# The opening of a one-core hybrid decoder layer: turns of nothing, six turns of x in a row, and a new order of the first products

## The chip, the cores and the metric

One core of a Trainium2 chip runs the whole layer. The metric is device time of one execution in microseconds, the median of several executions. TensorE (PE) does the matrix products and the 128x128 transposes ("turns"), VectorE (DVE), ScalarE (ACT) and GpSimd (POOL) the elementwise work; SyncE (SP) issues the large loads.

## The reference, cut to what matters

The reference is one layer of a decoder trunk on 512 tokens of width 1024, all float32. What the opening of the kernel computes is this part:

```python
mod = jax.nn.silu(c) @ w_ada[l] + b_ada[l]
sh1, sc1, gt1, sh2, sc2, gt2 = [m[:, None, :] for m in jnp.split(mod, N_MOD, axis=-1)]
h = rms_norm(x, g_norm_mix[l]) * (1.0 + sc1) + sh1
proj = h @ w_in[l]
```

The columns of proj then feed a gated recurrence and three groups of dilated attention; an output projection, a second conditioned norm, an up projection with a short convolution, a down projection and a last norm follow. None of that is touched by the change.

## The kernel before, in words

**Products in three passes.** Each float32 operand is split into a high part (rounded, written by a copy) and a low part (what is left, written by a subtraction). A product is three matmuls: high x high, low weight x high activation, high weight x low activation (lines 1320 to 1325). The weights come in units of 256 columns; for each unit ACT writes `w_hi` and POOL writes `w_lo`.

**The conditioning.** The first 2048 columns of mod (shift and scale of the first norm) are made on DVE, in four pairs of 512 columns (`pair_sums(j)`, line 1767): for eight row blocks k, acc += ada[j][:, k] * silu(c)[k], each step waiting for the one before. The result, `part`, is still to be summed over the partitions: `first_modulation(j)` on PE (line 1299) does it with four matmuls against a column of ones. Below these are called the ones of pair j. `modulated(j)` on DVE (line 1789) turns their result into the scale `a1` and the shift `mod` of two blocks of 128 features. `pair_sums(j)` holds `modulated(j-1)` after its first step (j = 1) or its second (j = 2, 3), lines 1784 and 1785.

**The normalised input.** ACT squares x, POOL takes the root, ACT and DVE write `xn_in`. PE turns it, eight feature blocks k with four turns each (`transposed_x(k)`, line 1307). Turned blocks 2 to 5 are copied out of PSUM by ACT (`kept_x`, line 921), since their banks are wanted for products; blocks 0, 1, 6, 7 stay. `first_h(j)` on ACT (line 901) writes, for the two blocks of pair j, `h_hi` and then `h_tmp` (the whole value) with the scale and shift of the pair. `low_h(k)` makes `h_lo`: on POOL (line 754) for k = 1 to 5, on DVE (line 1797) for k = 0, 6, 7.

**The growing products.** Units 0 and 1 of w_in are multiplied as h comes: `growing_products(j, u)` (line 1565) adds the two blocks of pair j to the two output tiles of unit u, 12 matmuls with 512 columns. For each block it takes high x high, low weight x high, then waits for `h_lo` and takes high x low. The weights of both units come in four shares of 512 columns each (`high_share` on ACT, `low_share` on POOL, lines 926 and 784).

**The order of the work.** It is written out by hand, one list per engine; an engine does its list in order and waits on semaphores. PE's list around the change is lines 1591 to 1608: the rows of small vectors, turns of blocks 0 to 3, ones of pair 0, turns of blocks 4 and 5, ten turns whose result nobody reads, products (0, 0), turns of blocks 6 and 7, ones of pair 1, products (0, 1), products (1, 0), ones of pair 2, products (1, 1), (2, 0), ones of pair 3, products (2, 1), (3, 0), (3, 1). After that unit 2 and all later units follow. ACT's list is lines 932 to 952, DVE's 1809 to 1829, POOL's 781 to 802. SP issues the loads of x, then of ada and of the weight shares in turn (lines 580 to 608) and waits for nothing but free places and, before unit 2, for the ones of pair 1 (line 607). PSUM banks are planned ahead in `plan_banks` (line 114): the turns of block 2 and the products ("g", 0, 0) share bank 0, one after the other.

Of the kernel before, what the change touches and what calls it, by code (L numbers as in the profile page):

```python
# [29 lines left out]
P = 128  # L30
D = 1024
S = 512
KT = D // P
# [191 lines left out]
def layer_kernel(nc, x, c, w_ada, b_ada, g_norm_mix, w_in, lb_logits, g_hg_norm, w_branch_a, w_branch_b, w_out,  # L225
                 g_norm_ffn, w_up, conv_w, conv_b, w_down, g_final, out):
    with ExitStack() as ctx:
# [3 lines left out]
        def at(name, kb, shape, dt=F32):  # L231
            return nc.alloc_sbuf_tensor_at(name, shape, dt, offset=BASE + int(kb * KB))
# [13 lines left out]
        xn_in = at("xn_in", 16, [P, TT, D])  # L246
# [94 lines left out]
        def small(name, cols, rows=P, dt=F32):  # L341
            nonlocal off
            t = at(name, off, [rows, cols], dt)
            off += -(-cols * 4 // 32) * 32 / KB
            return t

        ident = small("ident", P)
# [108 lines left out]
        def claim(eng, name):  # L456

            b, n = BANKS[name]
            if n:
                eng.wait_ge(free[b], n)  # L460
            return bank[b]

        def filled(ins, name):
            ins.then_inc(full[BANKS[name][0]], 1)

        def ready(eng, name):

            b, n = BANKS[name]
            eng.wait_ge(full[b], n + 1)
            return bank[b]  # L470

        def release(ins, name):

            ins.then_inc(free[BANKS[name][0]], 1)
# [394 lines left out]
        def _(act):  # L869
# [29 lines left out]
            b = ready(act, "cT")  # L899
            act.activation(csig[:, :], b[:, 0:KT], ACT.Sigmoid).then_inc(csig_done, 1)  # L900
            def first_h(j):

                act.wait_ge(mod1_done, j + 1)
                evacuated(act, ("mod1", j))
                for k in (2 * j, 2 * j + 1):
                    if k >= 4:
                        act.wait_ge(h_lo_done[k - 4], 1)
                    src = x_turned[:, k - 2, :] if 2 <= k < 6 else ready(act, ("xT", 0, k))[:, :]
                    if 2 <= k < 6:
                        evacuated(act, ("xT", 0, k))  # L910

                    def scaled(dst):
                        return act.activation(dst, src, ACT.Identity, scale=a1[:, k:k + 1], bias=mod[:, k:k + 1])

                    scaled(h_hi[:, k, :]).then_inc(h_hi_done, 1)
                    if 2 <= k < 6:
                        scaled(h_part(k)).then_inc(h_tmp_done, 1)
                    else:
                        release(scaled(h_part(k)), ("xT", 0, k))

            def kept_x(k):

                b = ready(act, ("xT", 0, k))
                release(act.activation(x_turned[:, k - 2, :], b[:, :], ACT.Copy), ("xT", 0, k))

            def high_share(j, u):

                cols = slice(512 * j, 512 * j + 512)
                act.activation(whi[u][:, cols], raw[u][:, cols],
                               ACT.Copy).then_inc(hi_share if j < KT // 2 - 1 else hi_done, 1)  # L930
# [9 lines left out]
            for j in range(KT // 2):  # L940
                act.wait_ge(share_in[j], 16 * 2)
                high_share(j, 0)
                high_share(j, 1)
                if j == 0:
                    kept_x(2)
                    kept_x(3)
                first_h(j)
                if j == 0:
                    kept_x(4)
                    kept_x(5)  # L950
                    act.wait_ge(lbd_done, 1)
                    act.activation(lb[:, :], lbd[:, :], ACT.Sigmoid).then_inc(lb_done, 1)

# [276 lines left out]
            i = STEPS - 1  # L1230
# [40 lines left out]
        def _(pe):  # L1271
            def mm(o, lhsT, rhs, start=True, stop=True, **kw):
                return pe.matmul(o, lhsT, rhs, start=start, stop=stop, **kw)  # L1273

            def transpose(o, i):
                return pe.transpose(o, i, ident[0:i.shape[0], 0:i.shape[0]])  # L1276
# [4 lines left out]
            b = claim(pe, "cT")  # L1281
            filled(transpose(b[:, 0:KT], c_rows[:, :]), "cT")

            def vector_rows():

                pe.wait_ge(vec_in, 16 * 7)
                b = claim(pe, "vec")
                transpose(b[:, 0:N_VEC], vec_rows[:, :])
                filled(transpose(b[:, N_VEC:N_VEC + 88], conv_rows[:, :]), "vec")
# [17 lines left out]
            def transposed_x(k):  # L1307
                b = claim(pe, ("xT", 0, k))
                if k == 0:
                    pe.wait_ge(xn_done[0], TT - 1)  # L1310
                    pe.wait_ge(xn_done[1], 1)
                for t in range(TT):
                    ins = transpose(b[:, t * P:(t + 1) * P], xn_in[:, t, k * P:(k + 1) * P])
                filled(ins, ("xT", 0, k))
# [250 lines left out]
            def growing_products(j, u):  # L1565

                if j < KT // 2 - 1:
                    pe.wait_ge(lo_share, 2 * j + u + 1)
                else:
                    pe.wait_ge(lo_done, u + 1)  # L1570
                parts = [w[u][:, :].rearrange("p (k c) -> p k c", c=256) for w in (whi, wlo)]
                if j == 0:
                    for t in range(2):
                        claim(pe, ("g", u, t))

                def both_tiles(k, w, a, stop):
                    for t in range(2):
                        o = bank[BANKS["g", u, t][0]]
                        ins = mm(o[:, :], w[:, k, t * P:(t + 1) * P], a[:, k, :], k == 0 and w is parts[0] and a is h_hi, stop,
                                 skip_group_check=True)  # L1580
                        if stop:
                            filled(ins, ("g", u, t))

                for k in (2 * j, 2 * j + 1):
                    pe.wait_ge(h_hi_done, k + 1)
                    both_tiles(k, parts[0], h_hi, False)
                    both_tiles(k, parts[1], h_hi, False)
                    pe.wait_ge(h_lo_done[k], 1)
                    both_tiles(k, parts[0], h_lo, k == KT - 1)

            vector_rows()
            for k in range(4):
                transposed_x(k)
            for j in range(KT // 2):
                first_modulation(j)
                if j:
                    growing_products(j - 1, 1)
                if j == 0:
                    for k in (4, 5):
                        transposed_x(k)  # L1600
                    b = claim(pe, ("g", 0, 0))
                    for i in range(10):
                        transpose(b[:, 0:P], xn_in[:, 0, 0:P])
                growing_products(j, 0)
                if j == 0:
                    for k in (6, 7):
                        transposed_x(k)
            growing_products(KT // 2 - 1, 1)
            for u in range(U_UP):
                if u >= 2:  # L1610
# [123 lines left out]
        def _(dve):  # L1734
            n_chain = [0]

            def link(ins):
                n_chain[0] += 1
                ins.then_inc(dchain, 1)
                dve.wait_ge(dchain, n_chain[0])  # L1740
# [3 lines left out]
            b = ready(dve, "cT")  # L1744
# [22 lines left out]
            def pair_sums(j):  # L1767

                acc = bank[6][:, :]
                if j:  # L1770
                    dve.wait_ge(pair_done, j)
                if j >= 2:
                    ready(dve, ("mod1", j - 2))
                for k in range(KT):
                    if k % 4 == 0:
                        dve.wait_ge(landings[2 * j + k // 4], 16 * 2)
                    sc = csilu[:, k:k + 1]
                    if k == 0:
                        link(ts(acc, ada[j][:, k, :], sc, None, ALU.mult))
                    elif k < KT - 1:  # L1780
                        link(stt(acc, ada[j][:, k, :], sc, acc, ALU.mult, ALU.add))  # L1781
                    else:
                        stt(part[:, j % 2, :], ada[j][:, k, :], sc, acc, ALU.mult, ALU.add).then_inc(pair_done, 1)
                    if j and k == (0 if j == 1 else 1):
                        modulated(j - 1)
                    if j == 1 and k == 3:
                        low_h(0)

            def modulated(j):

                b = ready(dve, ("mod1", j))
                cols = slice(2 * j, 2 * j + 2)
                link(tt(b[:, 2:4], b[:, 2:4], vec[:, G_MIX + 2 * j:G_MIX + 2 * j + 2], ALU.mult))
                tt(a1[:, cols], b[:, 2:4], weighted_bias[:, cols], ALU.add).then_inc(mod1_done, 1)
                release(tt(mod[:, cols], b[:, 0:2], vec[:, B_ADA + 2 * j:B_ADA + 2 * j + 2], ALU.add), ("mod1", j))
# [13 lines left out]
            b = ready(dve, "vec")  # L1809
# [562 lines left out]
            i = STEPS - 1  # L2372
# [72 lines left out]
```

## Time and profile before

| what | us |
|---|---|
| median of 3 runs (lowest to highest) | 920.46 (920.33 to 920.59) |
| the profiled execution, its own time | 920.37 |
| span of its trace, first to last instruction | 918.6 |
| PE busy | 893.9 (97%) |
| DVE, ACT, POOL busy | 585.6, 394.0, 441.9 |

Times in the rows are microseconds from the start of the span. A row of a timeline gives start, length, engine, line, operation, what it writes and reads, shape and number of instructions merged into it, and in brackets how long the engine stood idle just before and what ended that. Matmuls are pipelined: the length of one holds some 0.2 us in which the next already runs, so that the pace is read from starts.

### The profile page before, as it was taken

What the parts mean: (1) busy time and instruction counts of PE and PEld (TensorE: products, weight loads), DVE (VectorE), ACT (ScalarE), POOL (GpSimd) and SP (SyncE); (2) the same over time, 40 slices, a digit from 0 to 9 for tenths busy, and PEclk for the clock granted to TensorE, in tenths of its full rate; (3) what the DMA queues carried; (4) which work ended last, traced back from release to release, by engine and by line L of the source; (5) the groups of instructions that cost most, each with busy time, mean ns of one, the idle gap of its engine ahead of it and who ended that gap; (6) DMA issues with size and microseconds to landing.
All of it is one profiled execution on the core that took longest, in us unless ns stands there. A gap on an engine that the chain in (4) does not pass through costs nothing.

```text
span 918.6 us, 11808 instructions
## 1 busy us (share of the span) xinstructions
PE 893.9 (97%) x4388; PEld 755.3 (82%) x4388; DVE 585.6 (64%) x833; ACT 394.0 (43%) x518; POOL 441.9 (48%) x374
## 2 busy tenths in 40 slices
PE   3999999999999999999999999999999999999996
PEld 3888898988888888888888888888888888888884
DVE  4846668684558978975634527555444455576997
ACT  5634435252425233353322336544444444443534
POOL 2689535253424433444544445865555656541005
PEclk9999999999999999999999999999999999999998
DMA  9932221212252858344535132344443333445552
GB/s 312 297 127 92 92 92 47 92 46 92 90 181 96 274 166 275 111 138 144 172 129 206 61 130 100 94 136 137 137 137 137 130 126 109 137 147 192 199 179 96
DMA packets 99207, 129.93 MB, mean 141 GB/s; under 512 B 2718, under 2 KB 84826, under 8 KB 99166
## 3 DMA queue, kind: packets, MB, share of 16 engines
q1 hardware_dynamic: 98936, 129.28, 42.2%
q8 instruction: 28, 0.46, 0.2%
q10 hardware_dynamic: 230, 0.08, 0.0%
q14 instruction: 13, 0.11, 0.0%
HBM read 127.23 MB, written 2.13 MB: 141 GB/s over the span
## 4 chain that ended last, share of the span: by engine, by line
PE 40%; issue 30%; POOL 24%; DVE 4%; DMA 1%; ACT 1%; POOLq 0%; SPq 0%; DVEq 0%; ACTq 0%
PE bank L1273 39%; POOL w_lo L777 21%; DVE sl_lo L2312 1%; DMA x_in<-in_x_dram 1%; POOL xg L844 1%; POOL masks L713 1%; POOL masks L750 1%; PE bank L1276 1%; DVE bank L1781 1%; DMA sl_raw<-in_w_down_dram 0%; DVE sl_raw L2305 0%; POOL masks L748 0%; DVE xn_ffn L2182 0%; DVE mix_lo L2320 0%; DVE h_tmp2a L1836 0%
## 5 line engine op out<-in xcount | busy, mean ns | idle before, releaser
L777 POOL TENSOR_TENSOR w_lo<-w_raw,w_hi 128x512 fp32r<-128x512 f32 x248 | 358.2, 1475 | 347.6 <-ACT w_hi L873 343.1
L1273 PE MATMUL bank<-h_hi,w_hi 128*128 128x512 f32 (+1 forms) x880 | 339.5, 389 | 0.1
L1273 PE MATMUL bank<-h_lo,w_hi 128*128 128x512 f32 (+1 forms) x880 | 336.9, 386 | 0.0
L1273 PE MATMUL bank<-h_hi,w_lo 128*128 128x512 f32 (+1 forms) x880 | 260.9, 385 | 0.0
L1273 PEld LDWEIGHTS bank<-h_hi,w_lo 128*128 128x128 f32 x880 | 165.3, 188 | 33.2
L1273 PEld LDWEIGHTS bank<-h_lo,w_hi 128*128 128x128 f32 x880 | 165.1, 188 | 33.3 <-POOL h_lo L758 0.9
L1273 PEld LDWEIGHTS bank<-h_hi,w_hi 128*128 128x128 f32 x880 | 165.1, 188 | 32.9 <-POOL h_lo L764 0.3
L873 ACT ACTIVATE w_hi<-w_raw 128x2048 fp32r<-128x2048 f32 x61 | 116.7, 1913 | 170.4 <-PE bank L1273 170.2
L1273 PE MATMUL bank<-sl_hi,mix_hi 128*128 128x512 f32 x110 | 42.9, 390 | 0.0
L1273 PE MATMUL bank<-sl_hi,mix_lo 128*128 128x512 f32 x110 | 42.8, 389 | 0.0
L1273 PE MATMUL bank<-sl_lo,mix_hi 128*128 128x512 f32 x110 | 42.8, 389 | 0.0
L1204 ACT ACTIVATE sl_hi<-sl_raw 128x1536 fp32r<-128x1536 f32 (+1 forms) x22 | 28.0, 1273 | 30.5 <-DVE sl_raw L2303 15.4
L1168 ACT ACTIVATE gated_up<-bank,convc 128x512 f32<-128x512 f32 x22 | 15.9, 774 | 57.8 <-PE bank L1273 57.8
L2253 DVE TENSOR_TENSOR dn_raw<-dn_raw 128x1024 f32<-128x1024 f32 x11 | 17.2, 1560 | 36.3 <-DMA dn_raw<-in_w_down_dram 36.3
L2242 DVE SCALAR_TENSOR_TENSOR gated_up<-bank,convc,gated_up 128x511 f32<-128x511 f32 x22 | 16.4, 745 | 37.5 <-ACT gated_up L1168 37.5
L844 POOL TENSOR_TENSOR xg<-x,gf_row 128x512 f32<-128x512 f32 x6 | 7.7, 1290 | 67.4 <-DVE sl_lo L2312 67.2
L2261 DVE TENSOR_TENSOR gated_up<-gated_up,bank 128x512 f32<-128x512 f32 x22 | 15.0, 687 | 39.0 <-PE bank L1273 39.0
L827 POOL TENSOR_TENSOR dn_lo<-dn_raw,dn_hi 128x512 fp32r<-128x512 f32 x22 | 27.9, 1290 | 17.2 <-ACT dn_hi L1182 17.1
L2312 DVE TENSOR_TENSOR sl_lo<-sl_raw,sl_hi 128x1536 fp32r<-128x1536 f32 (+1 forms) x22 | 32.7, 1490 | 1.4 <-ACT sl_hi L1204 1.4
L1758 DVE SCALAR_TENSOR_TENSOR part<-ada,csilu,part 128x256 f32<-128x256 f32 x48 | 30.1, 627 | 0.0
L1038 ACT ACTIVATE prob<-prob,nmax 128x128 f32<-128x128 f32 (+1 forms) x48 | 20.0, 417 | 22.5 <-DVE nmax L2036 22.4
L1273 PE MATMUL bank<-w_hi,m_hi 128*128 128x512 f32 x64 | 25.1, 392 | 0.2 <-POOL w_lo L777 0.2
(289 smaller groups left out, 1393.3 us busy)
## 6 DMA issues: line engine op xcount, KB each, us to landing
w_raw<-in_w_in_dram SPq DMA_DIRECT2D x32, 1024.0 KB, 5.1
w_raw<-in_w_up_dram SPq DMA_DIRECT2D x22, 1024.0 KB, 5.1
ada<-in_w_ada_dram SPq DMA_DIRECT2D x16, 1024.0 KB, 5.4
dn_raw<-in_w_down_dram SPq DMA_DIRECT2D x11, 1024.0 KB, 4.8
sl_raw<-in_w_down_dram SPq DMA_DIRECT2D x22, 512.0 KB, 3.8
ada<-in_w_ada_dram SPq DMA_DIRECT2D x16, 512.0 KB, 8.7
w_raw<-in_w_out_dram SPq DMA_DIRECT2D x4, 1024.0 KB, 5.0
sl_raw<-in_w_down_dram SPq DMA_DIRECT2D x11, 256.0 KB, 4.3
```

Source lines behind the costliest of these rows:

```text
L777: ins = pool.tensor_tensor(wlo[slot][:, cols], raw[slot][:, cols], whi[slot][:, cols].bitcast(F32), ALU.subtract)
L827: ins = pool.tensor_tensor(dn_lo[:, b, :], dn_raw[:, 512 * (b + 1):512 * (b + 2)], dn_hi[:, b, :].bitcast(F32), ALU.subtract)
L844: pool.tensor_tensor(xg[:, t, cols], x1[:, t, cols], gf_row[:, cols], ALU.mult).then_inc(xg_done, 1)
L873: act.activation(whi[slot][:, :], raw[slot][:, :], ACT.Copy).then_inc(hi_done, 1)
L1038: ins = act.activation(prob[:, hh, at_:at_ + n], prob[:, hh, at_:at_ + n], ACT.Exp, scale=SCALE, bias=nmax[:, col:col + 1], accum_out=ssum ...
L1168: act.activation(gated_up[:, t, :], bank[bk][:, :], ACT.Identity, scale=CW[:, bass.ds(2 * i + (2 * FT + t), 1)], bias=CW[:, bass.ds(2 * i ...
L1204: act.activation(sl_hi[s_][:, 0:q, :], sl_raw[s_][:, 0:q, :], ACT.Copy).then_inc(slhi_done, 1)
L1273: return pe.matmul(o, lhsT, rhs, start=start, stop=stop, **kw)
L1758: ins = stt(dst, unit[:, k, :], sc, dst, ALU.mult, ALU.add)
L2242: stt(tt_, bank[bk][:, 0:S - 1], CW[:, bass.ds(2 * i + (FT + t), 1)], tt_, ALU.mult, ALU.add).then_inc(tap_done, 1)
L2253: tt(blocks[:, 1:3, :], blocks[:, 1:3, :], blocks[:, ::-3, :], ALU.subtract).then_inc(dn_diff, 1)
L2312: tt(sl_lo[s_][:, 0:q, :], sl_raw[s_][:, 0:q, :], sl_hi[s_][:, 0:q, :].bitcast(F32), ALU.subtract).then_inc(sllo_done, 1)
```

## The change

TensorE: 26 turns of the identity matrix, read by nobody, are put between the small vectors and the turns of x. Turns of blocks 4 and 5 move ahead of the ones of pair 0. The ten unread turns of x become six of the identity. Products (0, 1) move ahead of the ones of pair 1. Within each `growing_products` the four high-activation matmuls of both blocks come first, then the low-activation ones of both. ScalarE: the copies of blocks 4 and 5 move ahead of `first_h(0)`. VectorE: `modulated(0)` moves ahead of the first step of `pair_sums(1)`, `low_h(0)` from after its fourth step to after its second.

```diff
@@
                 if j == 0:
-                    kept_x(2)
-                    kept_x(3)
+                    for k in range(2, 6):
+                        kept_x(k)
                 first_h(j)
                 if j == 0:
-                    kept_x(4)
-                    kept_x(5)
                     act.wait_ge(lbd_done, 1)
@@
                     pe.wait_ge(h_hi_done, k + 1)
                     both_tiles(k, parts[0], h_hi, False)
                     both_tiles(k, parts[1], h_hi, False)
+                for k in (2 * j, 2 * j + 1):
                     pe.wait_ge(h_lo_done[k], 1)
                     both_tiles(k, parts[0], h_lo, k == KT - 1)
 
+            def unread_turns(name, n):
+
+                b = claim(pe, name)
+                for i in range(n):
+                    transpose(b[:, 0:P], ident[:, :])
+
             vector_rows()
-            for k in range(4):
+            unread_turns(("xT", 0, 2), 26)
+            for k in range(6):
                 transposed_x(k)
-            for j in range(KT // 2):
+            first_modulation(0)
+            unread_turns(("g", 0, 0), 6)
+            growing_products(0, 0)
+            for k in (6, 7):
+                transposed_x(k)
+            growing_products(0, 1)
+            first_modulation(1)
+            growing_products(1, 0)
+            for j in range(2, KT // 2):
                 first_modulation(j)
-                if j:
-                    growing_products(j - 1, 1)
-                if j == 0:
-                    for k in (4, 5):
-                        transposed_x(k)
-                    b = claim(pe, ("g", 0, 0))
-                    for i in range(10):
-                        transpose(b[:, 0:P], xn_in[:, 0, 0:P])
+                growing_products(j - 1, 1)
                 growing_products(j, 0)
-                if j == 0:
-                    for k in (6, 7):
-                        transposed_x(k)
             growing_products(KT // 2 - 1, 1)
@@
                 if j:
                     dve.wait_ge(pair_done, j)
+                if j == 1:
+                    modulated(0)
                 if j >= 2:
                     ready(dve, ("mod1", j - 2))
...
-                    if j and k == (0 if j == 1 else 1):
+                    if j > 1 and k == 1:
                         modulated(j - 1)
-                    if j == 1 and k == 3:
+                    if j == 1 and k == 1:
                         low_h(0)
```

## Rows read from the trace of the kernel before

**Rows 1.** The page, part 1: busy time, share of the span, instructions.
```profile
PE 893.9 (97%) x4388; PEld 755.3 (82%) x4388; DVE 585.6 (64%) x833; ACT 394.0 (43%) x518; POOL 441.9 (48%) x374
```

**Rows 2.** PE alone in stretches from 51 to 909 us: length, PE busy.
```profile
sum 858.00, PE 857.15; mean PE 171.43
```

**Rows 3.** Timeline of PE, opening, unit 2, and the last product.
```profile
9.64 0.35 PE L1276 MATMUL bank<-ident,conv_rows 88*128 88x88 f32 x1
15.64 3.68 PE L1276 MATMUL bank<-ident,xn_in 128*128 128x128 f32 x16 [5.65 <-ACT xn_in L939]
19.46 1.84 PE L1273 MATMUL bank<-ones,part 128*128 128x1 f32 x8
21.16 3.99 PE L1276 MATMUL bank<-ident,xn_in 128*128 128x128 f32 x18
24.89 0.72 PE L1273 MATMUL bank<-h_hi,w_hi 128*128 128x512 f32 x2
...
27.75 1.03 PE L1276 MATMUL bank<-ident,xn_in 128*128 128x128 f32 x8
28.62 0.95 PE L1273 MATMUL bank<-ones,part 128*128 128x1 f32 x8
29.43 0.71 PE L1273 MATMUL bank<-h_hi,w_hi 128*128 128x512 f32 x2
...
41.89 0.95 PE L1273 MATMUL bank<-ones,part 128*128 128x1 f32 x8
...
50.99 0.39 PE L1273 MATMUL bank<-h_hi,w_hi 128*128 128x512 f32 x1
...
58.24 3.79 PE L1273 MATMUL bank<-h_hi,w_lo 128*128 128x512 f32 x16
...
909.39 0.39 PE L1273 MATMUL bank<-sl_hi,mix_lo 128*128 128x512 f32 x1
```

**Rows 4.** Granted clock: stretch, its length, PE busy, then PEclk.
```profile
22.00:23.00 1.00, 1.00 (x7) 1.00 1.11 350
```

**Rows 5.** All engines at the end (PE, PEld, DVE, ACT, POOL), then PEclk.
```profile
912.00:912.50 0.50, 0.00 (x0) 0.00 (x0) 0.50 (x1) 0.50 (x1) 0.50 (x1) 0.91 0.00 0
912.50:913.00 0.50, 0.00 (x0) 0.00 (x0) 0.19 (x1) 0.50 (x2) 0.24 (x1) 0.50 0.00 0
```

**Rows 6.** Timeline of DVE, the pair sums and what lies between them.
```profile
18.57 0.75 DVE L1783 SCALAR_TENSOR_TENSOR part<-ada,csilu,bank 128x512 f32<-128x512 f32 x1
20.36 0.75 DVE L1779 TENSOR_SCALAR bank<-ada,csilu 128x512 f32<-128x512 f32 x1 [1.05 <-DMA ada<-in_w_ada_dram]
21.41 0.17 DVE L1793 TENSOR_TENSOR bank<-bank,vec 128x2 f32<-128x2 f32 x1 [0.29 <-PE bank L1273]
...
27.09 0.75 DVE L1783 SCALAR_TENSOR_TENSOR part<-ada,csilu,bank 128x512 f32<-128x512 f32 x1
...
29.68 0.17 DVE L1793 TENSOR_TENSOR bank<-bank,vec 128x2 f32<-128x2 f32 x1 [0.26 <-PE bank L1273]
...
30.02 3.91 DVE L1781 SCALAR_TENSOR_TENSOR bank<-ada,csilu,bank 128x512 f32<-128x512 f32 x5
...
38.44 2.34 DVE L1781 SCALAR_TENSOR_TENSOR bank<-ada,csilu,bank 128x512 f32<-128x512 f32 x3 [0.22 <-DMA ada<-in_w_ada_dram]
40.81 0.75 DVE L1783 SCALAR_TENSOR_TENSOR part<-ada,csilu,bank 128x512 f32<-128x512 f32 x1
```

**Rows 7.** Timeline of ACT: weight share 0, first h, copies of turned blocks.
```profile
17.27 1.15 ACT L929 ACTIVATE w_hi<-w_raw 128x512 fp32r<-128x512 f32 x2 [1.68 <-DMA w_raw<-in_w_in_dram]
...
21.92 0.78 ACT L913 ACTIVATE h_hi<-bank,mod,a 128x512 fp32r<-128x512 f32 x1 [1.97 <-DVE mod L1795]
...
24.58 1.09 ACT L924 ACTIVATE x_turned<-bank 128x512 f32<-128x512 f32 x2
```

**Rows 8.** Timeline of POOL: the low parts of h and of unit 2.
```profile
24.85 1.30 POOL L758 TENSOR_TENSOR h_lo<-h_tmp,h_hi 128x512 fp32r<-128x512 f32 x1 [4.38 <-ACT h_tmp L913]
...
48.18 5.05 POOL L777 TENSOR_TENSOR w_lo<-w_raw,w_hi 128x512 fp32r<-128x512 f32 x4 [4.47 <-DVE w_hi L1827]
```

## The prediction, as it was made

> **What bounds the kernel now.** I read the page's busy shares first: PE is busy 97% of the span [rows 1]. Then PE by stretches: from 51 to 909 us it stands idle 0.85 of 858 us [rows 2]. So nothing after the opening has room, and whatever moves the first product of unit 2, at 50.99 [rows 3], moves the end by as much. Everything the change touches lies before that product. The profiled execution took 920.37 us (span 918.6 and 1.8 around it), 0.09 below the median; I make the sum against it. A measurement of this kernel can tell about 0.2%, 1.84 us, from no change.
>
> Inside the opening PE looks busy from 15.64 on, but two things lie under that. First, its pace. The 18 turns (8 of x, 10 unread) from 21.16 to 24.89 took 3.73/18 = 0.207 us each, the 8 turns from 27.75 to 28.62 took 0.109, and a group of ones 1.70 and 0.81 [rows 3]: exactly the half, so 1.2 GHz up to about 24.9 and 2.4 after. The granted clock column says 1.00 in that stretch already [rows 4]; I go by the pace. Before the rise PE had done 9.2 us of turns and ones, and the first products were at full pace. At the other end the column does show the fall, between 912.0 and 912.5 [rows 5], some 2.6 us after the last product ended at 909.8 [rows 3].
>
> Second, DVE. Its pair sums run back to back at (3.91-0.76)/4 = 0.79 us a step, and from 18.57 to the end of pair 3 at 41.56 it waited only 1.05 (for ada), 0.29, 0.26 (for the ones) and 0.22 (for ada) [rows 6]. PE takes the ones of pair 3 at 41.89, 0.33 after DVE delivered, and needs 9.10 us from there to unit 2 [rows 3]. Most of that is three groups of 12 products of (3.79-0.39)/15 = 0.227 [rows 3], 8.2 us, and the ones. So the opening is a race: PE's list and DVE's list meet at each group of ones, and the end is the last pair's sum plus 9.1 us.
>
> **The change, part by part.**
>
> *26 unread turns.* They can start when the vector rows are done, at 10.0. At the half pace of 0.213 (1.70/8, the group of ones has the same pace as the turns) they take 5.5 us and end at 15.5, before x is there at 15.64 [rows 3]. They lie wholly in PE's idle time; if they ended late, x would wait for the rest. What they buy is the clock. I take it as up when x comes, since nothing but turns and ones stood before the rise in the old trace.
>
> *Six turns of x.* 24 x 0.109 = 2.6 us, done at 18.3, against 24 x 0.213 = 5.1, done at 20.8, at the half pace. Pair 0's sum is ready at 18.57+0.75 = 19.32 in both cases [rows 6], so PE has 1.1 us to spare at the full pace.
>
> *Ones of pair 0.* They start at 19.43 as before (19.46 less the weight load). At the full pace their result reaches DVE 1.17 us after that: pair 1's ones started loading at 28.51 and DVE went on at 29.68 [rows 3, 6]. So 20.60, where before it was 21.41.
>
> *`modulated(0)` ahead of the first step.* Before, that step ran at 20.36 while DVE waited for the ones; now it comes after them. DVE gains nothing here: from 20.36 to the end of pair 1 at 27.09+0.75 = 27.84 it took 7.48 us, of which 0.29 was waiting [rows 6]. The same 7.19 us from 20.60, and some 0.14 of wait for `h_tmp` of block 0, which `low_h(0)` now meets earlier, give 27.93. That is 0.1 late.
>
> *First h, four copies in a row.* ACT goes on 0.51 after DVE's first small step (21.92 against 21.41 [rows 6, 7]), so at 21.11 instead of 21.92. The four copies start when the weight share is split, at 18.45, and cost 0.5 each by the pitch of the two at 24.58 [rows 7]; they end at 20.5, before ACT is wanted. They would matter at the half pace, where block 5 is turned only at 20.8.
>
> *Six unread turns, products (0, 0).* Six turns, 0.65, fit in the pause. The first product follows `h_hi` at 21.11+0.78 = 21.9, so 3.0 us earlier than 24.89. But the last four of the twelve need POOL's low part of block 1. POOL started it 2.93 after the first h (24.85 against 21.92) and took 1.30 [rows 7, 8], so it is ready at 25.35, and products (0, 0) end at 25.35+0.45 = 25.8. High parts first keeps PE fed until 24.6; without that order PE would stand earlier, not longer.
>
> *Products (0, 1) ahead of the ones of pair 1.* 25.8 + 0.87 (turns of blocks 6, 7) + 2.72 = 29.4. Only then come the ones of pair 1, though their sum is there at 27.93. Before they ran at 28.62 [rows 3]. So 0.81 late: DVE, which reaches its wait at 29.5, gets them at 30.49 instead of 29.68 and waits 1.0 instead of 0.26. Who waits behind it: the rest of pair 2's sum, and ACT's `first_h(1)`, due at 31.0 instead of 30.19. PE has nothing left to cover that (products (0, 1) are used up) and stands some 1.5 us before products (1, 0).
>
> *From there to the end.* From 29.68 to the end of pair 3's sum at 41.56 DVE took 11.88, 0.22 of it the wait for ada, which a later DVE does not meet. 30.49 + 11.66 = 42.15, 0.6 later than 41.56. PE is there at 42.4, held by the low part of block 5 that follows the late `first_h(2)`. Ones at 42.5, and 9.1 us on: unit 2 starts at 51.6 instead of 50.99.
>
> *Queues.* No load is moved. SP's only wait in the stretch is for the ones of pair 1, ahead of unit 2's load; they come at 30.4, and SP was still issuing shares then. The high part of unit 2 comes 0.8 later on DVE, so its low part ends near 54 instead of 53.2; PE wants it at 58.24 [rows 3, 8], some 4 us of cover.
>
> *Sum.* 3.0 us gained at the first product; 1.9 of it left when products (0, 0) end, at 25.8 where 24.89 + 12 x 0.227 gave 27.7 before, since POOL's low part holds the last four; and all of it spent at the ones of pair 1, which come 0.81 later than before. Total +0.6: 920.37 + 0.6 = 921.0. Bounds: if the ones of pair 1 came in time, DVE would save its 0.26 and 0.22 waits and the sum would be -0.4, 920.0; some 0.5 of scatter in the small waits below that, 919.5. Above, the clock.
>
> **A rule against it.** The trace's rise at 24.9 followed turns and ones alone [rows 3]. The Trainium skill, "TensorE: Matmul & The Clock Gate", section "Part 4: PE-mode transpose", says the opposite: that the full clock does not engage for transposes, since they do not count as busy in the same way. By that rule the 26 turns buy nothing, and the kernel goes as the second rival below; on the rise the trace disagrees with it.
>
> **The rivals.**
>
> *1. The start counts in full.* If PE's list alone sets the end, the 3.0 us at the first product stay: 917.4. For it: PE is never idle long in the rows. Against it: DVE's four waits sum to 1.8, and it delivers pair 3 only 0.33 before PE takes it. Chance 0.06.
>
> *2. Turns do not raise the clock* (slower). Place: the turns at 15.64. They end at 20.8, the ones of pair 0 take 1.70, and DVE gets them 1.95 after their start (21.41 less 19.46), at 22.7: 2.1 later than in my sum. First h at 23.2, POOL's low part at 27.45, products (0, 1) end at 31.5, DVE goes on at 32.5 instead of 29.68. With the 0.22 that is +2.65, 923.0, if the products are at full pace at once, and about +3.6 if (0, 0) runs at the half pace. I take 923.5. It decides when x's turns go at 0.21. Against it the old rise at 24.9 [rows 3]; for it, that the granted clock column holds no event that confirms a rise there [rows 4]. Chance 0.08.
>
> *3. The clock is up and falls again* (slower). Place: from 18.3 to 21.9 PE has only the ones and six turns. At the end of the kernel it fell 2.6 us after the last product; the longest whole pause here is 1.1. If it falls, the 12 products of (0, 0) go at 0.45 each. Back by 25.4 it costs nothing, since POOL's low part is the limit; back only at 27.3 the group ends at 27.2, the ones of pair 1 reach DVE at 31.9, pair 3's sum is done at 31.9 + 11.66 = 43.6, and the sum is +2.0, 922.4. Chance 0.12 for the late return.
>
> *4. The late ones cost nothing*, 920.0 as worked out, if PE's list is some 0.9 shorter than I count. Chance 0.06.
>
> **The numbers.** Forecast 0.68, rivals 0.06, 0.08, 0.12, 0.06. Faster by over 0.2%: rival 1, 0.06. Slower: rivals 2 and 3, 0.20. Within: 0.74. The range runs from the lower bound, 919.5, to past rival 3, 923.0; rival 1 and most of rival 2 are left out.
>
> **What would show it.** Turns of x 0.109 apart from 15.64; first product near 21.9; products (0, 0) broken before the last four with POOL's low part named; ones of pair 1 near 29.4; DVE idle about 1.0 before `modulated(1)` and PE idle about 1.5 before products (1, 0); pair 3's sum at about 42.2; unit 2 at about 51.6. Turns 0.21 apart, or products 0.45 apart after 21.9, would put it on rival 2 or 3. Unit 2 before 50 would prove me wrong about DVE.

## The result, and the profile after

The changed kernel takes 921.75 us in the median (921.06 to 922.33, 20 runs), the kernel before 920.4 (919.55 to 921.47, 20 runs): a ratio of 1.0015, interval 1.0008 to 1.0021. It is slower by 1.35 us, a small loss that the interval separates from nothing, and below the 0.2% that the prediction took as the limit. Forecast were 921.0 and "within 0.2%"; 921.75 lies about halfway from there to rival 3's 922.4. The profiled execution took 922.01 (span 920.3).

The page, part 1, of the kernel after:

```profile
PE 896.9 (97%) x4410; PEld 757.4 (82%) x4410; DVE 583.6 (63%) x833; ACT 393.8 (43%) x518; POOL 442.3 (48%) x374
```

Beside [rows 1], PE has 22 instructions more (26 + 6 - 10) and 3.0 us more to do. The timeline of PE in the opening of the kernel after, columns as in [rows 3]; line 1274 is the turns, line 1271 everything else:

```profile
10.48 5.75 PE L1274 MATMUL bank<-ident 128*128 128x128 f32 x26
16.03 2.86 PE L1274 MATMUL bank<-ident,xn_in 128*128 128x128 f32 x24
19.61 1.02 PE L1271 MATMUL bank<-ones,part 128*128 128x1 f32 x8 [0.72 <-DVE part L1789]
20.50 0.85 PE L1274 MATMUL bank<-ident 128*128 128x128 f32 x6
22.18 0.70 PE L1271 MATMUL bank<-h_hi,w_hi 128*128 128x512 f32 x2 [0.82 <-ACT h_hi L913]
...
25.53 0.73 PE L1271 MATMUL bank<-h_lo,w_hi 128*128 128x512 f32 x2 [0.44 <-POOL h_lo L758]
26.09 1.03 PE L1274 MATMUL bank<-ident,xn_in 128*128 128x128 f32 x8
...
29.71 0.95 PE L1271 MATMUL bank<-ones,part 128*128 128x1 f32 x8
32.24 0.70 PE L1271 MATMUL bank<-h_hi,w_hi 128*128 128x512 f32 x2 [1.58 <-ACT h_hi L913]
32.78 0.65 PE L1271 MATMUL bank<-h_hi,w_lo 128*128 128x512 f32 x2
33.56 1.22 PE L1271 MATMUL bank<-h_hi,w_hi 128*128 128x512 f32 x2
34.58 1.05 PE L1271 MATMUL bank<-h_hi,w_lo 128*128 128x512 f32 x2
35.44 1.66 PE L1271 MATMUL bank<-h_lo,w_hi 128*128 128x512 f32 x4
36.93 0.95 PE L1271 MATMUL bank<-ones,part 128*128 128x1 f32 x8
...
43.49 0.95 PE L1271 MATMUL bank<-ones,part 128*128 128x1 f32 x8
...
52.55 0.39 PE L1271 MATMUL bank<-h_hi,w_hi 128*128 128x512 f32 x1
```

The 26 unread turns run at (16.03 - 10.48)/26 = 0.213 us each and fill the wait for x; the turns of x then go at (2.86 - 0.2)/24 = 0.11. The first product starts at 22.18 where it was 24.89. At the end of the rows unit 2 starts at 52.55 where it was 50.99 [rows 3]. So 2.7 us were gained at the first product, and at unit 2 the kernel is 1.56 late. The timeline of DVE in the same stretch shows where they meet (columns as in [rows 6]):

```profile
18.72 0.75 DVE L1789 SCALAR_TENSOR_TENSOR part<-ada,csilu,bank 128x512 f32<-128x512 f32 x1
20.75 0.17 DVE L1799 TENSOR_TENSOR bank<-bank,vec 128x2 f32<-128x2 f32 x1 [1.28 <-PE bank L1271]
...
27.39 0.75 DVE L1789 SCALAR_TENSOR_TENSOR part<-ada,csilu,bank 128x512 f32<-128x512 f32 x1
...
30.77 0.17 DVE L1799 TENSOR_TENSOR bank<-bank,vec 128x2 f32<-128x2 f32 x1 [1.05 <-PE bank L1271]
...
37.98 0.17 DVE L1799 TENSOR_TENSOR bank<-bank,vec 128x2 f32<-128x2 f32 x1 [0.59 <-PE bank L1271]
...
42.28 0.75 DVE L1789 SCALAR_TENSOR_TENSOR part<-ada,csilu,bank 128x512 f32<-128x512 f32 x1
```

Pair 0's last step starts 0.15 later than before (18.72 against 18.57 [rows 6]) because x came later in this execution; from that step to unit 2 it is 33.83 us, before 32.42, so 1.41 is the change's own in this pair of profiled executions. That distance is used below for every kernel, since it leaves the arrival of x out; it is read from one execution each. DVE has a wait of 1.05 for the ones of pair 1, and then one of 0.59, for the ones of pair 2, that the kernel before did not have. Behind the second lies the clock. Stretches of the kernel after (columns: from and to, length, PE, PEld, DVE, ACT, POOL busy, PEclk, DMA share, GB/s):

```profile
30.00:32.00 2.00, 0.66 (x6) 0.57 (x6) 1.16 (x5) 0.72 (x1) 1.10 (x1) 1.00 1.10 348
32.00:34.00 2.00, 1.63 (x5) 1.11 (x6) 1.93 (x3) 2.00 (x4) 1.05 (x1) 0.81 1.11 349
34.00:36.00 2.00, 2.00 (x6) 1.52 (x6) 1.89 (x4) 0.80 (x3) 1.51 (x2) 0.50 1.10 347
36.00:38.00 2.00, 2.00 (x13) 1.78 (x12) 1.37 (x3) 0.56 (x2) 1.88 (x2) 0.84 1.11 349
...
51.00:909.00 858.00, 857.10 (x4213) 724.36 (x4212) 547.33 (x771) 360.90 (x465) 416.81 (x341) 1.00 0.40 132
```

PE was busy 0.66 of 2 us from 30 to 32; the granted clock then falls within 32 to 34 (2 x 0.81 us is 1.24 at the full level and 0.76 at the half, so at some 33.2), stands at 1.2 GHz from 34 to 36, and is back within 36 to 38. The PE rows show the same in the pace: pairs of products 0.54 apart at 32.24 and 1.02 apart at 33.56. From 51 to 909 us PE stands idle 0.90, where it was 0.85 [rows 2]. The span is 1.7 longer and 1.56 of that is there at unit 2, so nearly the whole loss is in the opening.

### The profile page after: what moved, and what is told of

Its sections match the earlier page's. It is cut to its first block, busy times and chain, and to the rows that moved or that the text cites. A ratio compares the mean times of both kernels' runs of the same rounds, so it can differ in the third digit from the quotient of the medians.

```text
span 920.3 us, 11852 instructions
## 1 busy us (share of the span) xinstructions
PE 896.9 (97%) x4410; PEld 757.4 (82%) x4410; DVE 583.6 (63%) x833; ACT 393.8 (43%) x518; POOL 442.3 (48%) x374
## 4 chain that ended last, share of the span: by engine, by line
PE 39%; issue 30%; POOL 24%; DVE 4%; ACT 1%; DMA 1%; POOLq 0%; SPq 0%; DVEq 0%; ACTq 0%
PE bank L1271 39%; POOL w_lo L777 21%; DVE sl_lo L2318 1%; DMA x_in<-in_x_dram 1%; POOL xg L844 1%; POOL masks L713 1%; POOL masks L750 1%; DVE bank L1787 1%; ACT h_hi L913 0%; ACT h_tmp L913 0%; DMA sl_raw<-in_w_down_dram 0%; DVE sl_raw L2311 0%; DVE xn_ffn L2188 0%; POOL masks L748 0%; PE bank L1274 0%
## 5 line engine op out<-in xcount | busy, mean ns | idle before, releaser
L1271 PEld LDWEIGHTS bank<-h_hi,w_lo 128*128 128x128 f32 x880 | 165.6, 188 | 33.2
L1202 ACT ACTIVATE sl_hi<-sl_raw 128x1536 fp32r<-128x1536 f32 (+1 forms) x22 | 28.0, 1274 | 30.0 <-DVE sl_raw L2309 15.2
```

Of the source, the lines that this page charges most:

```text
L1202: act.activation(sl_hi[s_][:, 0:q, :], sl_raw[s_][:, 0:q, :], ACT.Copy).then_inc(slhi_done, 1)
```

## The experiments

The theory (A): the ones of pair 1 come late behind products (0, 1), and the pause that this makes before products (1, 0) lets the clock fall as well. Its rivals blame the clock alone, or some other part of the change (the unread turns, the order of the parts of h, the moved DVE steps). Each kernel stands beside runs of the kernel before on the same chip.

**Ones of pair 1 back ahead of products (0, 1)**, all else as in the change.

```diff
-            growing_products(0, 1)
             first_modulation(1)
+            growing_products(0, 1)
             growing_products(1, 0)
```

> The changed kernel with the ones of pair 1 put back ahead of products (0, 1). Theory A (the late ones of pair 1 are what costs): PE stands some 1.3 us after the turns of blocks 6 and 7 until pair 1's sum is there at 28.14, the ones reach DVE near 29.4 (30.77 in the changed kernel), DVE waits for them no more, pair 3's sum ends near 41.6 (43.03), unit 2 starts near 51.0 (52.55), and the time is about 920.4, that of the kernel before. Rival B (the ones cost nothing; the loss is the half clock near 33 to 36.6 alone): the clock falls in the new pause instead, or PE gives back in front of the ones what it saved behind them, and the time stays within 0.4 of 921.75.

920.86 against 920.5, ratio 1.0006 (0.9997 to 1.0015): no loss clear of the noise is left. The upper end of the interval is the change's own 1.0015; against the change itself the medians differ by 0.89 us, and the longest of these eleven, 921.30, is shorter than 18 of the change's 20. The timeline of PE in this kernel (columns here and below as in [rows 3]):

```profile
23.72 1.22 PE L1271 MATMUL bank<-h_hi,w_hi 128*128 128x512 f32 x2
...
28.59 1.02 PE L1271 MATMUL bank<-ones,part 128*128 128x1 f32 x8 [0.54 <-DVE part L1789]
...
51.32 0.39 PE L1271 MATMUL bank<-h_hi,w_hi 128*128 128x512 f32 x1
```

The timeline of DVE in it:

```profile
19.02 0.75 DVE L1789 SCALAR_TENSOR_TENSOR part<-ada,csilu,bank 128x512 f32<-128x512 f32 x1
...
30.06 0.17 DVE L1799 TENSOR_TENSOR bank<-bank,vec 128x2 f32<-128x2 f32 x1
...
38.85 2.34 DVE L1787 SCALAR_TENSOR_TENSOR bank<-ada,csilu,bank 128x512 f32<-128x512 f32 x3 [0.26 <-DMA ada<-in_w_ada_dram]
```

One stretch of it, with the granted clock behind the busy times:

```profile
24.00:26.00 2.00, 2.00 (x5) 1.54 (x6) 1.93 (x3) 0.43 (x2) 1.28 (x1) 0.50 1.10 347
```

PE now waits for DVE at the ones of pair 1 and DVE no longer waits for PE. Pair 0's step is at 19.02 here, so unit 2 comes 32.30 after it, 0.12 less than before. The clock fell in this execution too, but ten microseconds earlier: products (0, 0) ran at the half pace from 23.7, which is the stretch that rival 3 named. It cost nothing, because PE still had to wait 0.54 for pair 1's sum. In this kernel, then, the fall lay where DVE did not wait for PE afterwards. DVE meets the last load of ada instead, 0.26.

**Without the 26 unread turns**, all else as in the change.

```diff
             vector_rows()
-            unread_turns(("xT", 0, 2), 26)
             for k in range(6):
```

> The changed kernel without the 26 unread turns ahead of x. Theory A (turns alone bring the clock to 2.4 GHz): the 24 turns of x run 0.213 apart instead of 0.109, end near 21.1, the ones of pair 0 reach DVE near 23.2 instead of 20.75, and everything behind moves by about as much: 923.5 to 924.5. Rival C (turns do not raise the clock, the 26 buy nothing): x's turns are 0.109 apart without them too, or late turns are hidden, and the time stays within 0.4 of 921.75.

922.52 against 920.5, ratio 1.0023 (1.0014 to 1.0032). The timeline of PE in this kernel:

```profile
16.14 5.38 PE L1274 MATMUL bank<-ident,xn_in 128*128 128x128 f32 x24 [5.61 <-ACT xn_in L939]
21.32 1.15 PE L1271 MATMUL bank<-ones,part 128*128 128x1 f32 x8
22.33 0.85 PE L1274 MATMUL bank<-ident 128*128 128x128 f32 x6
```

The timeline of DVE in it:

```profile
22.58 0.17 DVE L1798 TENSOR_TENSOR bank<-bank,vec 128x2 f32<-128x2 f32 x1 [2.77 <-PE bank L1271]
```

The turns of x go at (5.38 - 0.2)/24 = 0.216, and DVE waits 2.77 for the ones of pair 0 instead of 1.28. This is rival 2's place, and the turns prove to be worth something there: 922.52 against 921.75, 0.77 us between the medians, 0.67 if each is taken against its own runs of before. I had expected 923.5 to 924.5, too much. The 24 turns of x are followed by ones that run mostly at the full pace (from their start to the next turn 1.01, where the half pace took 21.16 - 19.46 = 1.70 and the full 0.81 [rows 3]). Two of the eleven executions, 923.63 and this profiled one, 923.93, lie in the expected range, so this trace shows more than the median does.

**The pause filled**: 14 turns of x that repeat block 7, into the bank where it already lies, between the ones of pair 1 and products (1, 0). They leave the list's order as the change has it and take away only the idle PE.

```diff
             first_modulation(1)
+            b = bank[BANKS["xT", 0, 7][0]]
+            for i in range(14):
+                t = i % TT
+                transpose(b[:, t * P:(t + 1) * P], xn_in[:, t, 7 * P:8 * P])
             growing_products(1, 0)
```

> The changed kernel with 14 turns of block 7 made a second time (same values, same place) in PE's pause between the ones of pair 1 and products (1, 0). Theory A (the pause costs a fall of the clock, and the fall costs on top of the late ones): the granted clock stays at 1.00 from 30 to 40 us, the ones of pair 2 start near 36.1 instead of 36.93, DVE's wait of 0.59 for them goes, unit 2 starts 0.6 to 0.8 earlier, and the time is about 921.0. Rival D (the fall is hidden, DVE's list sets the end whatever PE's clock): the clock stays up and the time stays within 0.3 of 921.75.

921.46 against 920.5, ratio 1.0014 (1.0005 to 1.0023): by the times alone it can't be told from the change's 1.0015. I had expected about 921.0, and the rival's bound, within 0.3 of 921.75, is just met. The profile shows a difference. The timeline of PE in this kernel:

```profile
30.44 1.73 PE L1274 MATMUL bank<-ident,xn_in 128*128 128x128 f32 x14
...
36.17 0.95 PE L1271 MATMUL bank<-ones,part 128*128 128x1 f32 x8
...
51.91 0.39 PE L1271 MATMUL bank<-h_hi,w_hi 128*128 128x512 f32 x1
```

The timeline of DVE in it, pair 0's step and the step behind the ones of pair 2:

```profile
18.64 0.75 DVE L1793 SCALAR_TENSOR_TENSOR part<-ada,csilu,bank 128x512 f32<-128x512 f32 x1
...
37.34 0.17 DVE L1803 TENSOR_TENSOR bank<-bank,vec 128x2 f32<-128x2 f32 x1
```

Two stretches of it, to be held against those of the kernel after:

```profile
32.00:34.00 2.00, 1.85 (x8) 1.16 (x7) 1.93 (x3) 2.00 (x4) 1.14 (x1) 1.00 1.10 350
34.00:36.00 2.00, 1.50 (x7) 0.91 (x7) 1.89 (x4) 0.31 (x2) 1.44 (x2) 1.00 1.10 350
```

The clock stays up, the ones of pair 2 run at 36.17 instead of 36.93, and DVE's wait for them is gone. From pair 0's step (18.64) to unit 2 (51.91) it is 33.27: 0.85 more than before, 0.56 less than the change. So in these traces the late ones make 0.85 of the change's 1.41 us and the fall of the clock 0.56. In the times the difference is 0.3 to 0.4, too small for the intervals: that the fall costs something is likely, its size is not settled. The change's own runs point the same way: of its 20 executions the one with the highest mean granted clock, 0.997, is also the shortest, 921.06, and the other 19 have 0.993 to 0.995.

**The old order within a product group**, high and low parts block by block.

```diff
                     both_tiles(k, parts[1], h_hi, False)
-                for k in (2 * j, 2 * j + 1):
                     pe.wait_ge(h_lo_done[k], 1)
```

> The changed kernel with the old order inside each group of products: high parts, then the low part, block by block. Theory A: in products (0, 0) the last low part (POOL, block 1) still sets the end, so they end where they did, near 26.1; in products (1, 0) PE would meet the low part of block 2 in the middle of the group and stand there, so that group ends 0.2 to 0.5 later: 921.8 to 922.2. Rival E (high parts first is the one edit that pays): 922.5 or more. Rival F (it costs, since h_hi of the second block is what PE then waits for): 921.4 or less.

922.99 against 920.6, ratio 1.0030 (1.0019 to 1.0040). A miss: I had expected 921.8 to 922.2, and the time meets rival E's 922.5 or more. The timeline of PE in this kernel:

```profile
34.11 1.22 PE L1271 MATMUL bank<-h_lo,w_hi 128*128 128x512 f32 x2 [0.87 <-POOL h_lo L758]
```

The timeline of DVE in it:

```profile
38.46 0.17 DVE L1798 TENSOR_TENSOR bank<-bank,vec 128x2 f32<-128x2 f32 x1 [1.24 <-PE bank L1271]
```

Inside the change, then, high parts first are worth something, as the 26 turns are (rival E called them the only such edit; no run has them alone): 1.24 between the medians, 1.04 if each is taken against its own runs of before, and 0.68 in the profiled executions (34.51 from pair 0's step at 18.54 to unit 2 at 53.05). Its longest executions, 924.48 and 925.47, have the lowest mean granted clock, 0.991, so part of it may be the clock. I had looked for its worth in products (0, 0), where POOL's low part of block 1 sets the end in either order; it lies in products (1, 0), where PE stands 0.87 for the low part of block 2, already at the half clock, and DVE then waits 1.24 instead of 0.59.

**The kernel before with the 26 unread turns, and nothing else.**

```diff
             vector_rows()
+            b = claim(pe, ("xT", 0, 2))
+            for i in range(26):
+                transpose(b[:, 0:P], ident[:, :])
             for k in range(4):
```

> The kernel before with the 26 unread turns alone, all else as it was. Theory A: x's turns run 0.109 apart, the ones of pair 0 reach DVE near 20.7, but modulated(0) still follows the first step of pair 1 and starts near 21.3 (21.41 before); the first product is at 22.7 or so instead of 24.89, the ones of pair 1 run as soon as their sum is there, near 28.0 (28.62 before), and DVE loses its waits of 0.29 and 0.26: 919.9 to 920.4, with the last pair's load of ada as the floor. Rival: the turns cost by themselves (a late x, contention), 921 or more.

920.69 against 920.5, ratio 1.0003 (0.9994 to 1.0012): no gain, where I had expected 919.9 to 920.4. The timeline of DVE in this kernel:

```profile
29.39 0.17 DVE L1796 TENSOR_TENSOR bank<-bank,vec 128x2 f32<-128x2 f32 x1
...
38.62 2.34 DVE L1784 SCALAR_TENSOR_TENSOR bank<-ada,csilu,bank 128x512 f32<-128x512 f32 x3 [0.69 <-DMA ada<-in_w_ada_dram]
```

The turns do their work (DVE no longer waits for the ones, and its step at 29.68 [rows 6] comes at 29.39), and DVE hands it all to the next wait, 0.69 for the last load of ada, which was 0.22. That step starts 19.86 after pair 0's step here, 19.83 in the kernel with the ones first, and 38.44 - 18.57 = 19.87 in the kernel before [rows 6]: a floor that none of these three orders of PE's list moves, and unit 2 comes 32.42 after pair 0's step (18.76 to 51.18), as before. From 12 to 40 us the loads run at a steady 346 to 354 GB/s in all three.

**Past the change: the ones first, and the low part of block 0 on POOL instead of DVE.**

```diff
-                if 0 < j < KT // 2 - 1:
+                if j < KT // 2 - 1:
                     low_h(2 * j)
...
-                    if j == 1 and k == 1:
-                        low_h(0)
```

> The changed kernel with the ones of pair 1 ahead of products (0, 1), and the low part of block 0 made by POOL ahead of block 1's, so that DVE's sum of pair 1 is 0.8 us shorter. POOL has nothing else between 20.5 and 24.2. If DVE's list sets the end all the way, unit 2 starts 0.8 earlier than in the kernel with the ones first: 920.0. If the last load of ada (landed near 38.5 us in every trace so far, followed by four steps of pair 3) is the floor, DVE only waits longer for it, by about 0.8 more than the 0.26 of the kernel with the ones first, pair 3's sum stays near 41.8, and the time stays near 920.6 to 920.9. I expect the second.

920.73 against 920.6, ratio 1.0003 (0.9994 to 1.0012). DVE has one step less and delivers pair 1 at 27.14, but then waits three times for ada, 0.23, 0.69 and 1.02. Loads are the limit again, and the last one even comes later: DVE's step behind it starts 20.67 after pair 0's (18.49 to 39.16), where it was 19.87.

**The same, and the high parts of products (2, 0) and (2, 1) ahead of the ones of pair 3**, their low parts behind.

```diff
...
+            first_modulation(2)
+            growing_products(1, 1)
+            growing_high(2, 0)
+            growing_high(2, 1)
+            first_modulation(3)
+            growing_low(2, 0)
+            growing_low(2, 1)
```

> As the kernel with the low part of block 0 on POOL, and PE takes the high parts of products (2, 0) and (2, 1) together ahead of the ones of pair 3, their low parts behind them. If what is left is the stretch from the last load of ada to unit 2 (pair 3's sum at 41.8, then 9.1 us of PE), this takes 24 - 12 - 4 = 8 products, 1.8 us, out of it, of which 1.2 to 1.4 can be had before pair 3's h arrives near 44.3: unit 2 near 50.0, 919.0 to 919.6. If PE cannot reach those products earlier, because (2, 0) waits for its h or the clock falls again, the time stays near 920.5.

920.14 against 920.6, ratio 0.9992 (0.9983 to 1.0001). The best of all: it beats the change, and lies 0.46 below the kernel before, with an interval that just reaches no difference. I had expected 919.0 to 919.6. The timeline of DVE in this kernel:

```profile
39.35 2.34 DVE L1811 SCALAR_TENSOR_TENSOR bank<-ada,csilu,bank 128x512 f32<-128x512 f32 x3 [1.02 <-DMA ada<-in_w_ada_dram]
```

From this step to unit 2 (51.13) it is 11.78, where the kernel before needed 50.99 - 38.44 = 12.55 [rows 3, 6], so the order saves 0.77 behind the last load. But the load came 20.50 after pair 0's step (18.85) instead of 19.87, and took most of it back.

**The same idea for all pairs**, so that PE always has high parts to do before each group of ones; and once more with 8 and 12 unread turns about the ones of pair 0 to hold the clock.

```diff
...
+            for u in range(2):
+                high(2, u)
+                high(3, u)
+            first_modulation(2)
+            for u in range(2):
+                low(2, u)
+                low(3, u)
...
```

> As the kernel with pair 2's products together, and PE's list is filled throughout: turns of blocks 6 and 7 between the high and the low parts of products (0, 0), the first high parts of (0, 1) ahead of the ones of pair 1, the high parts of both units of pair 1 ahead of the ones of pair 2. If PE's own waits are what is left, unit 2 starts 0.5 to 0.9 earlier than there: 919.3 to 919.7, and the kernel beats the one before. If the loads of ada (each pair later on DVE waits for them once DVE is early) are the floor, the time stays at 920.1 or so.

> The same with 8 more unread turns ahead of the ones of pair 0 and 12 instead of 6 behind them, in pauses of PE of 1.0 and 0.7 us. If the clock's fall between 20 and 26 us still costs something in that list, the time is 0.2 to 0.5 under the kernel without these turns and the granted clock stays at 1.00 from 20 to 30 us; if the fall lies under POOL's low part of block 1, as I think, there is no difference beyond 0.3.

920.8 (1.0004, 0.9995 to 1.0013) and 920.79 (1.0000, 0.9991 to 1.0009) against 920.6. The timeline of DVE in the first:

```profile
39.91 2.34 DVE L1826 SCALAR_TENSOR_TENSOR bank<-ada,csilu,bank 128x512 f32<-128x512 f32 x3 [2.31 <-DMA ada<-in_w_ada_dram]
```

DVE is now so early that it stands 2.31 for the load; the granted clock is 1.00 in every stretch from 20 to 40 in both, and neither is faster. For the first I had expected 919.3 to 919.7, or 920.1 with the loads as the floor; 920.8 misses both. Why the last load lands later in these last four kernels (20.50 to 21.29 after pair 0's step, against 19.87) was not settled.

**The change once more**, on the chip of the last two.

> The changed kernel once more, on the chip of these two: 921.4 to 922.0, and a fall of the granted clock in most executions (a mean of 0.995 or less where the kernel before has 0.997).

921.83 against 920.6, ratio 1.0013 (1.0004 to 1.0022), as the first time. Six of its eleven executions have a mean granted clock of 0.994 (median 921.94), five 0.996 to 0.998 (median 921.65). Its profiled execution, 922.61, shows two falls of the clock with the same program: at some 22.7 and again before products (1, 0) start at 33.31. The timeline of PE in it:

```profile
22.71 1.18 PE L1271 MATMUL bank<-h_hi,w_hi 128*128 128x512 f32 x2 [0.83 <-ACT h_hi L913]
...
26.21 1.10 PE L1271 MATMUL bank<-h_lo,w_hi 128*128 128x512 f32 x4
```

The timeline of DVE in it:

```profile
19.25 0.75 DVE L1789 SCALAR_TENSOR_TENSOR part<-ada,csilu,bank 128x512 f32<-128x512 f32 x1
...
31.84 0.17 DVE L1799 TENSOR_TENSOR bank<-bank,vec 128x2 f32<-128x2 f32 x1 [1.59 <-PE bank L1271]
...
38.62 0.17 DVE L1799 TENSOR_TENSOR bank<-bank,vec 128x2 f32<-128x2 f32 x1 [0.16 <-PE bank L1271]
```

Here the first fall is not free. Products (0, 0) start at the half pace, so that at 26.21 all four low-activation products are still to come, the ones of pair 1 run late (at 30.79), and DVE waits 1.59 for them where it waited 1.05; for the ones of pair 2 it then waits 0.16 instead of 0.59. Unit 2 comes 33.95 after pair 0's step (at 53.20), about as late as in the first profile, 33.83: the cost of the clock lies at another hand-over.

## Why the prediction was right, and where its sum was short

The direction, the class and the larger part of the mechanism held: gained at the first product, spent at the ones of pair 1. The size did not: 1.35 us in the times where 0.6 was forecast. Step by step, with the 0.15 by which this execution started late taken off:

- "26 unread turns" and "Six turns of x": turns of x 0.11 apart, as forecast. The 26 ended at 16.03, some 0.2 after x was due; the ones of pair 0 still waited 0.72 for DVE.
- "Ones of pair 0" at DVE 20.60 forecast, 20.60 measured.
- "`modulated(0)` ahead of the first step": pair 1's sum 27.93 forecast, 28.14 - 0.15 = 27.99 measured.
- "Six unread turns, products (0, 0)": first product 21.9 and 22.03; POOL's low part held the last two, not the last four as named (the other two need block 0's, which DVE makes), end 25.8 and 25.94. The forecast end, 25.35 + 0.45, had counted two.
- "Products (0, 1) ahead of the ones of pair 1": ones 29.4 and 29.56, DVE going on at 30.49 and 30.62, its wait 1.0 and 1.05, PE's pause 1.5 and 1.58.
- "From there to the end": from DVE's step to the end of pair 3's sum I had 11.66; it took 43.03 - 30.77 = 12.26. The 0.60 too much is the wait of 0.59 for the ones of pair 2. Pair 3's sum came at 42.88 instead of 42.15, unit 2 at 52.40 instead of 51.6.

So the term that was too small is the last one: +0.6 forecast, and 1.41 in the trace, 1.35 in the times. The trace with the filled pause puts 0.85 of it on the late ones, which is the forecast's step with 0.25 of small lengths on top (0.13 up to DVE's step behind the ones of pair 1, 0.04 to pair 3's sum, 0.08 to unit 2), and 0.56 on the clock. **The failed step** is the sentence that PE "stands some 1.5 us before products (1, 0)": I costed the pause itself and took products (1, 0) at full pace behind it. Rival 3 had the mechanism, with a late clock and products at 0.45, but its place, 18.3 to 21.9, was wrong for this profiled execution: the longest pause of the new order is the one I had worked out myself and not held against the clock (the rival calls 1.1 the longest whole pause, beside my own 1.5).

In the second profile of the same program rival 3's place was right as well: the clock fell at some 22.7 and, by the granted clock of 0.97 from 26 to 28 us, was back at some 26.1. That is 25.4 once the 0.68 is taken off by which this execution started late (19.25 against 18.57), and the rival had a return by 25.4 as costing nothing. It cost 1.59 - 1.05 = 0.54 of DVE's waiting, since all four low-activation products still lay ahead and not only the two that POOL's low part held. The 0.12 was for a late return in that one place; that the clock falls somewhere in the opening is what 19 of the first 20 executions of the change suggest, with a mean clock of 0.993 to 0.995 where the kernel before has 0.996 to 0.998.

"The start counts in full" fell as argued: 2.7 us at the first product, nothing of it left at unit 2. "The late ones cost nothing" needed PE's list to be shorter; with the ones early again the kernel takes 920.86, not 920.0, since the lower bound's 0.26 and 0.22 are not both to be had: DVE, freed of PE, waits for ada. There I mistook a wait of 0.22 for slack; it was a floor.

"Turns do not raise the clock": in the kernel after PE had done 28 turns and nothing else from 10.16 to 16.03, the last 26 of them 0.213 apart, and the turns of x that follow are 0.11 apart. The trace shows that turns alone raise it; the ones at 21.32 in the kernel without the 26 turns, which follow 24 turns of x, agree with 1.01 against 1.70. The Trainium skill, "TensorE: Matmul & The Clock Gate", section "Part 4: PE-mode transpose", says that the full clock does not engage for transposes; the measurement, 0.213 before and 0.11 after with turns alone, decides against it here. In that rival's sum the +2.65 should read 2.60 (32.5 - 29.68 - 0.22), and the prediction's "exactly the half" is 0.53 for the turns and 0.48 for the ones; neither moves the forecast.

## What to carry to other kernels

In an opening where two engines hand work back and forth, as here, earlier work on one was worth nothing unless the next hand-over came earlier too: put the small product that the other engine waits for ahead of the large ones, even if TensorE then stands for a moment. Before costing a new order, look at what the freed engine waits for next; a wait of 0.2 us on a load may be the floor of the whole stretch. Price each new pause of TensorE twice, as idle time and as a possible fall of the clock in the products behind it.

## What the runs showed of the hardware that was not expected

- The clock's fall is not fixed by the program. Two executions of the changed kernel fell once (33.2) and twice (22.7 and about 33); the kernel with the ones first fell at 23.2. Ahead of each PE had done ones, with six turns or none, beside pauses of 0.83 to 1.58 us. The same pauses of 0.98 and 0.83 about the ones of pair 0 went by without a fall in the kernels with the filled pause and with all pairs. Filled pauses (14 repeated turns; the list filled for all pairs with 20 unread turns) showed none in the profile, and all eleven executions of both have a mean granted clock of 0.996 to 0.998, like the kernel before; which execution falls stays open.
- Where the clock fell decided what it cost, in one trace each: 0.56 us in products (1, 0), behind which DVE waits, 0.54 more wait of DVE in products (0, 0) of the change, and nothing in products (0, 0) of the kernel with the ones first, where DVE's sum was the limit.
- The granted clock column reads 1.00 from the start of the opening, while the unread turns at 10.5 to 16.0 run at the half pace of 0.213; after the first fall it agrees with the pace (0.50 with products 1.02 apart by pairs). Early in a trace the pace is the safer reading.
